# Smaller mixer buffers, fp32-matmul statistics and an iterated schedule in a hybrid decoder layer on eight cores

**Trace summary.** The page is one execution under the profiler, slowest core; times in us unless marked ns, Lnnn a source line. Parts: engine busy times, 40 slices in busy tenths (PEclk is TensorE's granted clock), DMA queues, the critical chain, the costliest instruction groups (busy, mean ns, idle before and its releaser), DMA issues.

```text
span 823.2 us, 11005 instructions; the slowest of 8 cores (814.8 to 823.2 us)
## 1 busy us (share of the span) xinstructions
PE 714.4 (87%) x3550; PEld 325.0 (39%) x3620; DVE 486.2 (59%) x555; ACT 367.3 (45%) x517; POOL 311.3 (38%) x282
## 2 busy tenths in 40 slices
PE   4887397888887764988989999999999999999995
PEld 1232143343433322443434444444444444444442
DVE  0525475878965568565767777222477777772222
ACT  2157847676344775454544544111244444441111
POOL 4002313327388786465443444100144444431000
PEclk9797788999998897999999999999999999999998
DMA  9930542004225445876694544132354444411231
GB/s 193 194 96 1 172 135 102 3 1 179 103 77 180 154 147 116 185 147 168 133 154 65 78 76 81 61 124 106 110 102 76 75 77 77 78 23 51 103 125 54
DMA packets 23671, 86.12 MB, mean 105 GB/s; under 512 B 2880, under 2 KB 3392, under 8 KB 22592
## 3 DMA queue, kind: packets, MB, share of 16 engines
q0 software_dynamic: 9504, 33.33, 25.0%
q1 hardware_dynamic: 14112, 52.10, 18.2%
HBM read 101.96 MB, written 16.78 MB: 144 GB/s over the span
## 4 chain that ended last, share of the span: by engine, by line
PE 70%; issue 9%; DVE 6%; POOL 6%; ACT 5%; DMA 3%; POOLq 0%; DVEq 0%; ACTq 0%; SPq 0%
PE ps L532 69%; POOL xe L508 2%; DMA wu<-w_up_r 2%; DVE ye L512 1%; POOL st L508 1%; ACT PT L503 1%; POOL st L518 1%; POOL sq L508 1%; DMA xt<-x 1%; ACT junk L503 1%; DVE tv L512 1%; DMA xT<-xT 1%; ACT L503 1%; DVE h2b L512 1%; DVE hT L512 1%
## 5 line engine op out<-in xcount | busy, mean ns | idle before, releaser
L532 PE MATMUL ps<-h2T,wu 128*128 128x512 bf16 x1378 | 306.4, 382 | 8.4 <-DMA wu<-w_up_r 2.9
L532 PEld LDWEIGHTS ps<-h2T,wu 128*128 128x128 bf16 x1408 | 138.0, 98 | 173.5 <-issue 10.9
L508 POOL TENSOR_TENSOR u<-tg,tv 128x1024 bf16<-128x1024 f32 x44 | 103.3, 2349 | 147.0 <-DVE tv L508 74.3
L532 PE MATMUL ps<-wdn,u 128*128 128x512 bf16 x690 | 151.6, 379 | 0.7
L512 DVE SCALAR_TENSOR_TENSOR tg<-ps,pp,tg 128x1023 f32<-128x1023 f32 x88 | 112.8, 1282 | 41.0 <-ACT fprev L503 16.5
L512 DVE SCALAR_TENSOR_TENSOR tv<-ps,pp,tv 128x1023 f32<-128x1023 f32 x88 | 112.8, 1282 | 29.2 <-ACT fprev L503 14.3
L532 PE MATMUL ps<-hT,wc 128*128 128x512 bf16 x403 | 106.6, 411 | 18.8 <-DVE hT L512 10.4
L532 PEld LDWEIGHTS ps<-wdn,u 128*128 128x128 bf16 x704 | 68.8, 98 | 83.1 <-issue 0.3
L503 ACT ACTIVATE tv<-ps,pp 128x1024 f32<-128x1024 f32 x44 | 52.9, 1203 | 88.6 <-PE ps L532 88.6
L512 DVE SCALAR_TENSOR_TENSOR yf<-ps,st,g 128x1024 f32<-128x1024 f32 x16 | 20.5, 1284 | 111.2 <-POOL st L508 65.6
L503 ACT ACTIVATE tg<-ps,pp 128x1024 f32<-128x1024 f32 x44 | 52.9, 1203 | 60.7 <-PE ps L532 56.0
(11 more groups left out here) (104 smaller groups left out, 704.3 us busy)
## 6 DMA issues: line engine op xcount, KB each, us to landing
wu<-w_up_r POOLq DMA_DIRECT2D x44, 512.0 KB, 6.0
xT<-xT SPq DMA_DIRECT2D x16, 512.0 KB, 6.4
xe<-x SPq DMA_DIRECT2D x16, 512.0 KB, 3.7
out<-xe SPq DMA_DIRECT2D x16, 512.0 KB, 2.8
xf<-out SPq DMA_DIRECT2D x16, 512.0 KB, 3.5
out<-xf SPq DMA_DIRECT2D x16, 512.0 KB, 2.6
xt<-x SPq DMA_DIRECT2D x8, 512.0 KB, 5.2
wo<-w_out_r SPq DMA_DIRECT2D x4, 1024.0 KB, 5.2
```

Of the source, the lines that this page charges most:

```text
L508: return P.op(eng, lambda e: e.tensor_tensor(out=AP_(out), in0=AP_(in0), in1=AP_(in1), op=op), reads, writes, dur)
L532: return (lambda e: e.matmul(AP_(out), lhsT=lhsT, rhs=rhs, start=start, stop=stop), tuple(reads), tuple(writes), max(n / 2400.0 + 0.003, 0 ...
```

**Starting point.**

| | before |
|---|---|
| time, median of 3 runs (lowest to highest) | 822.35 us (821.2 to 826.17) |
| profiled execution, own time | 824.79 us |
| profiled execution, span of the slowest core (cores 814.8 to 823.2) | 823.2 us |
| TensorE busy | 714.4 us (87%) |
| VectorE busy | 486.2 us (59%) |
| ScalarE busy | 367.3 us (45%) |
| GpSimd busy | 311.3 us (38%) |
| mean granted TensorE clock, core 2 | 0.946 |
| TensorE's share of the chain that ended last | 70% |

**Reference program.**

```python
def reference(x, ...):                                   # x: (8, 2048, 1024), D_FF = 2816
    h = rmsnorm(x, norm_mix_pre)
    q, k, v, lx, lg = split(h @ w_in)                    # 1024 -> 1792
    attn = sliding_window_attention(q, k, v, sinks)      # window 128, ALiBi, sinks, 8 q heads on 2 kv heads
    lx = causal_dwconv(lx, lru_conv_w, lru_conv_b)       # width 4
    lru = rg_lru(lx, w_a, b_a, w_x, b_x, lam)            # gates, then a scan over the positions
    lru = lru * gelu(lg)
    merged = concat(rmsnorm(attn), rmsnorm(lru))
    x = x + rmsnorm(merged @ w_out)                      # output stage of the mixer
    f = rmsnorm(x) @ w_up                                # 1024 -> 5632
    gate, val = split(causal_dwconv(f, ffn_conv_w, b))   # width 3
    f = (gelu(gate) * val) @ w_down                      # 2816 -> 1024
    return x + rmsnorm(f)
```

**Modification.**

- The recurrent block's buffers hold one pair of chunks instead of two; of `tha`, `a2`, `xcb` and `sq` there is one, of `xc` and `thx` two in turn. Its result overwrites `gl`. Attention has 3 exponent tiles for 4 and 5 output tiles for 8; `hT` is two fixed buffers.
- All four row groups take the first norm's statistics by fp32 matmuls, with their own three `sqx` tiles; the second load of x, its squares and the diagonal matmuls are gone.
- The output stage adds the residual by a DMA that accumulates x into `ye`, for GpSimd's addition. Its weights and buffers are allocated before the projection of group 2, and the output stage of each group is issued one group earlier. `h2T` is one buffer per row group.
- The channel mixer's first units are offered earlier: 8 before the output stage of group 2, 6 more before that of group 3. The second half's `u` tiles are allocated anew.
- The schedule is made 40 times; each pass ranks the operations by their latest start in the best schedule so far plus random jitter, and the shortest by the cost model is kept. Some costs of GpSimd and of the fp32 matmul (1340 for 2048) are other.

```diff
 
+    NPASS = 40
+    SPREAD = 3.0
+
     def schedule(self):
 
         ops = self.ops
-        alld = [set().union(*o.deps) for o in ops]
-        succ = [[] for _ in ops]
+        self.alld = [set().union(*o.deps) for o in ops]
+        self.succ = [[] for _ in ops]
+        for o in ops:
+            for d in self.alld[o.idx]:
+                self.succ[d].append(o.idx)
+        rank = [(o.prio, o.idx) for o in ops]
+        best = None
+        rng = np.random.RandomState(1)
+        for _ in range(self.NPASS):
+            got = self.place(rank)
+            if got is not None and (best is None or got[0] < best[0]):
+                best = got
+                ls = self.latest(best)
+            jit = rng.uniform(-self.SPREAD, self.SPREAD, len(ops))
+            rank = [(ls[i] + jit[i], i) for i in range(len(ops))]
+        _, order, fins, banks, extra = best
+        for o in ops:
+            o.fin = fins[o.idx]
+            o.deps[0] = o.deps[0] | extra.get(o.idx, set())
+        for v in self.vps.values():
+            v.bank = banks[v.vid]
+        self.order = order
+        return order
...
+    def latest(self, got):
+        end, order, fins, _, extra = got
+        ops = self.ops
+        ls = [None] * len(ops)
+        succ = [list(x) for x in self.succ]
+        for i, ds in extra.items():
+            for d in ds:
+                succ[d].append(i)
+        pos = {}
+        for e in ENGS:
+            for k, o in enumerate(order[e]):
+                pos[o.idx] = (e, k)
+        seq = sorted(range(len(ops)), key=lambda i: (fins[i] - ops[i].dur, i), reverse=True)
+        nxt = {e: end for e in ENGS}
+        for i in seq:
+            o = ops[i]
+            t = end
+            for s_ in succ[i]:
+                p = ops[s_]
+                if ls[s_] is None:
+                    continue
+                lat = LAT_SAME if p.eng == o.eng else (LAT_PE if o.eng == "pe" else LAT_X)
+                if o.eng == "pe" and p.eng == "pe":
+                    lat = 0.0
+                off = max((f for f, ds in zip(p.offs, p.deps) if i in ds), default=0.0)
+                t = min(t, ls[s_] + off - lat)
+            if o.is_dma:
+                t -= 2.4 + o.nbytes / 215e3
+            t = min(t, nxt[o.eng])
+            ls[i] = t - o.dur
+            nxt[o.eng] = ls[i]
+        return ls
...
+    def place(self, rank):
+
...
-                    cands.append((eff, o.prio, i, t, got))
+                    cands.append((eff, rank[i], i, t, got))
                 if not cands:
                     continue
                 t0 = min(c[0] for c in cands)
-                win = 0.02
-                c = min((c for c in cands if c[0] <= t0 + win), key=lambda c: (c[1], c[2]))
+                win = 0.15
+                c = min((c for c in cands if c[0] <= t0 + win), key=lambda c: c[1])
...
-        dur = 0.14 + n / fast / 960.0 if eng == "dve" else 0.15 + n * 0.00215
+        dur = 0.14 + n / fast / 960.0 if eng == "dve" else (0.9 if op == ALU.pow else 0.2 + n * 0.0021)
...
-        dur = 0.14 + n / fast / 960.0 if eng == "dve" else 0.12 + n * 0.00105
+        dur = 0.14 + n / fast / 960.0 if eng == "dve" else 0.28 + n * 0.0013
...
+    def add_dma(out, in_, nbytes, reads, writes, slot):
+
+        return P.op("pool", lambda e: e.dma_start(out=out, in_=in_, accum_op=ALU.add), reads, writes, 0.6, dma=True,
+                    slot=slot, nbytes=nbytes)
...
-    junk = {1024: [A.alloc("junk", [128, 1024], BF16) for _ in range(2)],
-            512: [A.alloc("junk", [128, 512], BF16) for _ in range(2)]}
-    jn = {1024: 0, 512: 0}
-
-    def jk(n_=1024):
-        j = junk[n_][jn[n_] % 2]
-        jn[n_] += 1
+    junk = [A.alloc("junk", [128, 512], BF16)]
+    jn = [0]
+
+    def jk():
+        j = junk[0]
+        jn[0] += 1
         return j[:], j.k()
 
-    XT_N = 3
-    xt = [A.alloc("xt", [128, D], F32) for _ in range(XT_N)]
+    sqx = [A.alloc("sqx", [128, TB], F32) for _ in range(3)]
+    rbs = [A.alloc("rbs", [128, TB], F32)]
+    epsc = A.alloc("epsc", [128, 1], F32)
...
-    def a_stats(b):
-
-        d = blk[b]
-        d["ms"], d["rs"] = stat(4), stat(4)
-        for j in range(4):
-            t = 4 * b + j
-            load_x(t)
-            xb = xt[t % XT_N]
-            jt, jkey = jk()
-            act(jt, xb[:], AF.Square, [xb.k()], [st.k("ms", b, j), jkey], 1024, scale=1.0 / 32,
-                accum=sv(d["ms"] + j))
-        rsqrt(d["rs"], d["ms"], 4, [st.k("ms", b, j) for j in range(4)], st.k("rs", b))
-
-    dgb = [A.alloc("dg", [128, 128], F32) for _ in range(4)]
+    hTb = []
 
     def a_norm(b):
 
         d = blk[b]
         rb = vp(1, "rbc")
-        items = []
-        for j in range(4):
-            dg = dgb[j]
-            ts("dve", dg[:], identf[:], sv(d["rs"] + j), None, ALU.mult, ALU.bypass,
-               [identf.k(), st.k("rs", b)], [dg.k()], 128)
-            items.append(mmi(rb.at(lambda p, j=j: p[:, 0, j * 128:(j + 1) * 128]), onesf[:], dg[:], True, True,
-                             [onesf.k(), dg.k()], rb.keys(), 512))
-        pe(items)
-        hT = d["hT"] = A.alloc("hT", [128, 8, TB], BF16)
+        rs = rbs[0]
+        for q_ in range(4):
+            for cc in range(2):
+                sq_ = sqx[(2 * q_ + cc) % 3]
+                act(sq_[:], d["xT"][q_][:, cc, :], AF.Square, [d["xT"][q_].k()], [sq_.k()], 512)
+                pe([mmi(rb.flat(), onesf[:], sq_[:], q_ + cc == 0, q_ + cc == 4, [onesf.k(), sq_.k()], rb.keys(), 1340)])
+        act(rs[:], rb.flat(), AF.Ln, rb.keys() + [epsc.k()], [rs.k()], 512, scale=1.0 / 1024, bias=epsc[:, 0:1], tset="N")
+        act(rs[:], rs[:], AF.Exp, [rs.k()], [rs.k()], 512, scale=-0.5, tset="N")
+        hT = d["hT"] = hTb[b % 2]
         for c in range(8):
             xTt = d["xT"][c // 2]
-            stt(hT[:, c, :], xTt[:, c % 2, :], pp[:, PP_GP + c:PP_GP + c + 1], rb.flat(), ALU.mult, ALU.mult,
-                PPK + [xTt.k()] + rb.keys(), [hT.k(c)], 512)
-
-    def a_norm_pe(b):
-
-        d = blk[b]
-        rb = vp(1, "rbc")
-        items = []
-        for q_ in range(4):
-            sq_ = xt[q_ % XT_N]
-            for cc in range(2):
-                act(sq_[:, cc * 512:(cc + 1) * 512], d["xT"][q_][:, cc, :], AF.Square, [d["xT"][q_].k()],
-                    [sq_.k(), sq_.k(cc)], 512)
-                items.append(mmi(rb.flat(), onesf[:], sq_[:, cc * 512:(cc + 1) * 512], q_ + cc == 0, q_ + cc == 4,
-                                 [onesf.k(), sq_.k(), sq_.k(cc)], rb.keys(), 2048))
-                pe([items[-1]])
-        act(rbs[:], rb.flat(), AF.Ln, rb.keys() + [epsc.k()], [rbs.k()], 512, scale=1.0 / 1024, bias=epsc[:, 0:1], tset="N")
-        act(rbs[:], rbs[:], AF.Exp, [rbs.k()], [rbs.k()], 512, scale=-0.5, tset="N")
-        hT = d["hT"] = A.alloc("hT", [128, 8, TB], BF16)
-        for c in range(8):
-            xTt = d["xT"][c // 2]
-            stt(hT[:, c, :], xTt[:, c % 2, :], pp[:, PP_GP + c:PP_GP + c + 1], rbs[:], ALU.mult, ALU.mult,
-                PPK + [xTt.k(), rbs.k()], [hT.k(c)], 512)
+            stt(hT[:, c, :], xTt[:, c % 2, :], pp[:, PP_GP + c:PP_GP + c + 1], rs[:], ALU.mult, ALU.mult,
+                PPK + [xTt.k(), rs.k()], [hT.k(c)], 512)
...
+    DR = {"xc": 2, "tha": 1, "thx": 2, "a2": 1, "xcb": 1, "sq": 1}
+
     def d_alloc():
-        for n_ in ("xc", "tha", "thx", "a2"):
-            D_[n_] = A.alloc(n_, [128, 4, TB], F32)
-        D_["xcb"] = A.alloc("xcb", [128, 4, TB], BF16)
...
-        lru = d["lru"] = A.alloc("lru", [128, 4, TB], BF16)
+        lru = d["lru"] = gl
+        car = D_["car"][0]
+        sl = vp(1, "ssl")
+        d["s8"], d["p8"], d["f4"], d["ep"] = stat(8), stat(8), stat(4), stat(4)
         for p_ in range(2):
+            xc, tha, thx, a2, xcb, sq = (D_[n_][(2 * b + p_) % DR[n_]] for n_ in ("xc", "tha", "thx", "a2", "xcb", "sq"))
...
-            tt("pool", xc[:, ps2, :], xc[:, ps2, :], a2[:, ps2, :], ALU.mult, ks(xc) + ks(a2), ks(xc), 1024)
-            stt(thx[:, ps2, :], thx[:, ps2, :], 1.0, xc[:, ps2, :], ALU.add, ALU.mult, ks(thx) + ks(xc), ks(thx), 1024)
-            for c in cs:
+            tt("pool", a2[:], tha[:], tha[:], ALU.mult, ks(tha), ks(a2), 1024)
+            act(a2[:], a2[:], AF.Ln, ks(a2), ks(a2), 1024, scale=-0.25, bias=0.25, tset="N")
+            act(a2[:], a2[:], AF.Exp, ks(a2), ks(a2), 1024, scale=0.5, tset="N")
+            tt("pool", a2[:], xc[:], a2[:], ALU.mult, ks(xc) + ks(a2), ks(a2), 1024)
+            stt(thx[:], thx[:], 1.0, a2[:], ALU.add, ALU.mult, ks(thx) + ks(a2), ks(thx), 1024)
...
+            items = []
+            for j in range(4):
+                for cc in range(2):
+                    col = 4 * p_ + j
+                    items.append(mmi(sl.at(lambda p, col=col: p[:, 0, col:col + 1]), sq[:, cc, j * 128:(j + 1) * 128],
+                                     oneb[:, 0:1], cc == 0, cc == 1, [sq.k(cc), oneb.k()], sl.keys(), 1))
+            pe(items)
...
```

(200 more changed lines are left out.)

23 lines of the change are left out of this document (5 added, 18 removed).

**Effect.** Faster: a run takes 0.67% less time than it did.

| | before | after |
|---|---|---|
| time, median | 822.68 us (20 runs) | 817.2 us (20 runs) |
| ratio to before | | 0.9933, 95% interval 0.9915 to 0.995 |
| span by core in the profiled execution | 814.8 to 823.2 us, median 819.2 | 808.6 to 815.0 us, median 811.8 |
| TensorE busy, slowest core | 714.4 us | 721.0 us |
| VectorE, ScalarE, GpSimd busy | 486.2, 367.3, 311.3 us | 481.7, 385.6, 272.9 us |

The kernel is 0.7% faster: 5.5 us of the 15 us that were forecast. The time lies inside the stated range; of the three cases it is "within 1%". In some executions of every kernel some cores are granted a lower clock and end late; the longest of these are left out of the ratios, and where a time needs it the spans of single cores are given.

A forecast was written before the change was run, and what follows sets the result against it. The prediction took TensorE to bound the kernel, with idle time from 180 to 340 us. Its terms, -24 - 6 + 19 - 4 = -15 us, gave 807 us, range 788 to 830 us.

The forecast's parts named there:

- within 1%: Whole kernel: time within 1% of the kernel before, chance 0.20; faster by over 1% had 0.60, slower by over 1% 0.20.
- Filled holes: TensorE, 180 to 340 us: earlier channel-mixer units and output stage fill about 24 of 43 idle us.
- A denser TensorE: TensorE, 180 to 340 us: with fewer idle gaps, it gives back about 6 us of granted clock.
- Statistics: TensorE, two more row groups: 32 added fp32 instructions cost 21 us, less 2.1 us for diagonal matmuls, so +19 us.
- The search over orders: Whole schedule: the better order by the repeated scheduler saves 4 us.
- The accumulating DMA: Output stage: replaces 42.2 us of GpSimd residual additions off a chain pipelined over tiles; counted as nothing.
- The rival: Recurrent block: single buffers delay the second pair, idle time stays, statistics are paid; about 840 us; slower by over 1%: 0.20.

**Why the direction was right and the size wrong.**

**The main cause.** The kernel is faster, 817.2 us for 822.7, because TensorE is idle for less time and its instructions run at a higher granted clock. The gain is 5.5 us instead of 15 because the holes in TensorE's work were mostly moved and not filled. Channel-mixer units do stand in TensorE's waits beside the last two row groups: on a core near the median, core 1, 47 us of their matmuls are done before 340 us, for 7 us before the change. But the row groups' own work moved later with its waits, and by 500 us only 23 channel-mixer matmuls more are done (704 for 681), some 5 us. TensorE's idle time over that core's whole span fell from 99 to 90 us, where 24 us were forecast. How much is left idle hangs on the order that the search happens to pick: with the same operations and SBUF buffers, and only another seed of the random jitter, that core is idle for 82 us and ends at 797.5 us for 811.6, and the kernel's ratio to before is 0.981 for 0.993.

**The sum, term by term.** On core 1 the span fell by 6.4 us: 9.0 us less idle (forecast 24), 10 us more of statistics (forecast 19; busy time of the fp32 statistics matmuls, 24.4 to 34.7 us), and some 8 us less busy time of the other instructions, nearly the same in number (an estimate, from busy times of 718.9 and 721.5 us; forecast 6, as clock). So two errors, of 15 and of 9 us, in part cancelled. That the sum came out with the right sign owes something to this.

**Filled holes, forecast -24 us of the 43 idle from 180 to 340 us: the step that failed.** The mechanism was right and the stretch too short. There the idle time did fall, by 14 us on core 1, but the last row groups' mixer work moved later and brought its waits along: the last `h2T` copy on ScalarE starts at a median of 476 us, for 390 us, and from 400 to 460 us 9.3 us are idle on core 1 where none were. The net is -9 us, over the first 500 us as over the whole span, and even that holds work that was added: with the new statistics matmuls made cheap, so that TensorE has the same work as before the change, it is -3.7 us. A hole was priced where it was seen, without the new hole that the moved work opens. The 43 us were too many as well: the core that was read lacks some matmul records there, and the cores with all of them were idle for 35 to 41 us.

**A denser TensorE gives back 6 us of clock.** About right. In the first 500 us of core 1 the granted clock rose from 0.91 to 0.94, most of it from 300 to 340 us, 0.72 to 0.96 of full speed. With only two levels, 1.2 and 2.4 GHz, a mean of 0.72 is over half of the stretch at the lower one (0.56 x 0.5 + 0.44 = 0.72), and 0.96 nearly none. With the cheap statistics, which make TensorE's work the same as before the change, core 1 is busy for 5.0 us less than before. No run held the clock fixed, so that this is the clock's share is argued and not shown.

**Statistics, forecast +19 us.** Wrong, and twice over. The term took the duration of one instruction (667 ns) as its cost, but the instructions overlap: eight in a row took 3.60 us, 0.45 us each, so the 32 added ones are 14 us of work; with the diagonal matmuls gone, the busy time of all statistics matmuls on core 1 rose by 10 us. And that work is nearly free where it stands. With the 16 matmuls of row groups 2 and 3 made bf16 and every order kept, the time was 816.5 us for 817.2, the ratios 0.9931 and 0.9933; core 1 was busy 7.6 us less from 100 to 260 us and ended 2.3 us earlier. TensorE is the busiest engine of the kernel, but in that stretch it is idle for 16.7 of 160 us on core 1, its fixed order waits there for ScalarE and VectorE, and the first channel-mixer matmul comes only at 258.8 us (median of the cores).

**The search over orders, forecast -4 us.** Open as a term. Given to the kernel before, with its window and its costs, it made that 1.0% slower, where its own model saw 9 us of gain over the first pass (802.1 for 811.0 us). In the changed kernel one pass instead of 40 left the first four cores 4 us later (median 816.1 for 811.8), as forecast, but that is one execution. And there two seeds with modelled times 1.6 us apart (772.4 and 774.0 us), the longer one faster, ended 14 us apart on core 1. The model promised 800.1 us for the kernel before, under its old costs, and 772.4 us for the one after, a gain of 28 us, and 5.5 us came. It is not blind to large differences: for the order with few channel-mixer units it gives 834.6 us, 62 us more, and 55 us more were measured. Some of its errors can be seen: it has no granted clock, and it counts an fp32 statistics call at 0.56 us where 0.9 us are measured. Which of them misled it was not tried.

**The accumulating DMA, counted as nothing.** That was right here. It lands 5.8 us after its issue, where the GpSimd addition took 2.6 us, but ScalarE waits for it for 17.3 us in all on core 1, and waited 29.2 us for the addition. TensorE's waits for what comes behind it, `h2b`, are the same as before, 9.8 us for 9.7 on core 1. In the run with few channel-mixer units, where the output tiles went one at a time, it took 5.3 of the 21.6 us of a tile.

**Two costs that the forecast did not have.** The new order issues 512 KB of `w_out` before the last quarter of `xT`, and the first projection starts at 31.5 us for 28.2 us. Putting that one DMA back moved the start to 28.2 us and the median core by 2.5 us, but the measured time stayed at 817.2 us; the executions of both kernels scatter by more than these 2 us, so a gain of that size in the time is not excluded. And ScalarE loads its tables 26 times for 14, 15.4 us more; whether any of it reaches the end was not tried.

**The rival, about 840 us through serial recurrent buffers.** It did not come with the channel-mixer units beside the mixer. That the mixer by itself became slower is likely. With only 3 of these units offered before the last output stage, for 14, and the rest of the change kept, the kernel took 872.6 us, and on core 1 the last `h2T` copy starts at 455 us, for 390 us before the change, though only 98 more channel-mixer matmuls (some 21 us) were done by then. How much of this is the recurrent buffers was not tried: the output tiles' serial order is in the number too.

**What stays open.** No run gave the kernel before the earlier channel-mixer units alone, or took the smaller buffers or the earlier output stages alone out of the kernel after, so what each of them is worth is not shown. Nor is it why the chosen order leaves more idle than the other seed's; the difference is spread over several stretches.

**What to carry to other kernels.**

When work is moved beside other work, add up TensorE's idle time over the whole part of the kernel that is not full, before and after, and not in the hole that is to be filled. First see that the core that you read has all its matmul records, since a missing one looks like idle time. Price work added to TensorE by where it stands: in a stretch in which its fixed order waits for others and nothing else is ready, 8 us of matmuls were worth 2. When an order is picked by a cost model, measure several orders that the model holds equal before crediting or blaming the structure: here their scatter was larger than the whole effect of the change.

**What was not expected of the hardware.**

- Two orders of the same operations, modelled 0.2% apart, ended 1.8% apart on core 1 (797.5 and 811.6 us).
- An fp32 `128x512` matmul record shows a duration of 592 to 667 ns, but eight in a row took 3.60 us, 0.45 us each; a cost read from the 667 ns is too high by half.
- A 512 KB DMA that accumulates into SBUF landed 5.8 us after issue (median; 2.6 to 15.3 us on core 1), the plain load of the same rows 3.7 us.
- The slowest of eight cores hides small gains: a start 3.3 us earlier moved the median core of the profiled execution by 2.5 us, and left the median time at 817.2 us.
